# Multiplications of ones into unread PSUM columns in front of 24 waits of TensorE in a decoder layer

### What does this kernel compute?

```python
def decoder_layer(x, conv4_buf, lru_h0, conv31_buf, mem_k, mem_v, p):
    x = x + FFN_RES * rmsnorm(swiglu(rmsnorm(x, p['g_ff1_pre']), p['ff1_w_gate'], p['ff1_w_up'], p['ff1_w_down']), p['g_ff1_post'])
    mix, new_conv4, new_h, new_conv31 = token_mixer(rmsnorm(x, p['g_mix_pre']), conv4_buf, lru_h0, conv31_buf, p)
    x = x + rmsnorm(mix, p['g_mix_post'])
    x = x + rmsnorm(memory_attention(rmsnorm(x, p['g_mem_pre']), mem_k, mem_v, p['w_q'], p['w_o']), p['g_mem_post'])
    x = x + FFN_RES * rmsnorm(swiglu(rmsnorm(x, p['g_ff2_pre']), p['ff2_w_gate'], p['ff2_w_up'], p['ff2_w_down']), p['g_ff2_post'])
    return x, new_conv4, new_h, new_conv31

def token_mixer(h, conv4_buf, lru_h0, conv31_buf, p):
    z = h @ p['w_in']
    z_x, z_g, z_v, z_gate = jnp.split(z, [D_LRU, 2 * D_LRU, 2 * D_LRU + D_CONV], axis=-1)
    xc, new_conv4 = causal_dwconv(z_x, conv4_buf, p['lru_conv_w'], p['lru_conv_b'])
    lru, new_h = rg_lru(xc, lru_h0, p['lru_w_a'], p['lru_b_a'], p['lru_w_x'], p['lru_b_x'], p['lru_lambda'])
    y_lru = jax.nn.gelu(z_g) * lru
    glu = z_v * jax.nn.sigmoid(z_gate)
    c, new_conv31 = causal_dwconv(glu, conv31_buf, p['conf_conv_w'], p['conf_conv_b'])
    y_conf = jax.nn.silu(layernorm(c, p['conf_ln_g'], p['conf_ln_b']))
    out = jnp.concatenate([y_lru, y_conf], axis=-1) @ p['w_out']
    return out, new_conv4, new_h, new_conv31
```

### What does the change do?

`unread` issues matmuls of the 128x128 tile of ones by itself into columns 384 to 511 of a PSUM bank that TensorE holds at that point. No instruction reads these columns there. The table gives the number of such matmuls at each of 24 places, 374 in all; each place stands ahead of a wait of TensorE for ScalarE or VectorE. Four of the places lie in the first sums of the first pass. At one place, the sum ahead of f1 of half a in the first pass, a wait for ScalarE's `yrstd_ln` is put in front as well. All else stays.

```diff
--- before.py
+++ after.py
@@ -94,6 +94,13 @@
 T0 = {"a": [0, 640, 1280], "b": [384, 1024, 1664]}
 S_IN, S_OUT = 0, 1
 PARTS = ((0, 256), (256, 384))
+SPARE = {
+    ("sum", "f0", "a", 0): 26, ("sum", "f0", "a", 2): 22, ("sum", "f0", "b", 0): 20, ("sum", "f0", "b", 1): 12, ("lr", 0, "a", 7): 8,
+    ("cv", 0, "b", 7): 18, ("lr", 0, "b", 7): 38, ("back", 0, "a", 2): 10, ("back", 0, "a", 4): 8, ("back", 0, "a", 5): 8,
+    ("back", 0, "a", 7): 8, ("ysum", 0, "at", "a"): 10, ("sum", 0, "f1", "a"): 40, ("lr", 1, "a", 7): 11, ("lr", 1, "b", 6): 22,
+    ("ln", 1, "a"): 10, ("y", 1, "a", 0): 6, ("back", 1, "a", 2): 12, ("back", 1, "a", 4): 8, ("back", 1, "b", 4): 15,
+    ("lr", 2, "b", 6): 22, ("cv4", 2, "b", 7): 14, ("back", 2, "a", 2): 18, ("back", 2, "a", 4): 8,
+}
 NTAP = 9
 SELW = 32
 BACKW = 32
@@ -457,6 +464,11 @@
 
                 return ps[banks.take(pe, name, BANKS, sig, *event)]
 
+            def unread(b, *site):
+
+                for _ in range(SPARE.get(site, 0)):
+                    pe.matmul(b[:, W:512], ones[:, :], ones[:, :], start=True, stop=True)
+
             def group(out, pairs):
                 n = len(pairs)
                 for k, (l, m) in enumerate(pairs):
@@ -468,6 +480,11 @@
                 for d in range(8):
                     if d:
                         yield
+                    if (si, tag) == (0, "f0"):
+                        unread(ps[0], "sum", tag, g.sid, d)
+                    if d == 0 and ("sum", si, tag, g.sid) in SPARE:
+                        pe.wait_ge(*act_norm("yrstd_ln", si, PREV[tag], g.sid))
+                        unread(ps[g.stat], "sum", si, tag, g.sid)
                     pe.wait_ge(*act_norm("sq", si, tag, g.sid, d))
                     ins = pe.matmul(ps[g.stat][:, :n], ones[:, :], g.hT[:, d, :n], start=(d == 0), stop=(d == 7))
                 ins.then_inc(*pe_norm.up("sum", si, tag, g.sid))
@@ -496,6 +513,7 @@
 
             def postsum(si, tag, g):
                 n = n_out(g.sid, si, tag)
+                unread(ps[g.stat], "ysum", si, tag, g.sid)
                 pe.wait_ge(*dve_norm("yadd", si, tag, g.sid, 7))
                 pe.matmul(ps[g.stat][:, :n], ones[:, :], g.xcb[:, :n], start=True, stop=True).then_inc(*pe_norm.up("ysum", si, tag, g.sid))
 
@@ -584,6 +602,7 @@
                 m = pr // 4
                 tp = [slab(si, "mx", "tp", c, i) for i in range(3)]
                 b = bank(("cv4", si, sid, c), act_mix, "xc", si, sid, c)
+                unread(b, "cv4", si, sid, c)
                 pe.wait_ge(*dve_mix("zx", si, sid, c))
                 for k in range(4):
                     ins = pe.matmul(b[:, :pr], tp[2][:, (4 + k) * 128:(5 + k) * 128], g.Zx[c % 2][:, k:k + pr], start=(k == 0), stop=(k == 3))
@@ -593,6 +612,7 @@
                 ins.then_inc(*pe_mix.up("cv4", si, sid, c))
                 yield
                 b = bank(("cv", si, sid, c), dve_mix, "cv", si, sid, c)
+                unread(b, "cv", si, sid, c)
                 pe.wait_ge(*dve_mix("ys" if n > pr else "y", si, sid, c))
                 bv = b[:, :n].rearrange("p (g j) -> p g j", g=4)
                 for f in range(4):
@@ -615,6 +635,7 @@
                 if si == 0 and sid == "a" and c == 0:
                     pe.wait_ge(*in_wlru("wlru"))
                 b = bank(("lr", si, sid, c), act_mix, "tr", si, sid, c)
+                unread(b, "lr", si, sid, c)
                 pe.wait_ge(*act_mix("xcb", si, sid, c))
                 pe.matmul(b[:, :n], wlru[:, c, 0, :], g.xcb[:, :n], start=True, stop=True).then_inc(*pe_mix.up("lr", si, sid, c))
                 b = bank(("li", si, sid, c), act_mix, "ti", si, sid, c)
@@ -626,6 +647,7 @@
                 sv = slab(si, "mx", "out", d)[:, :].rearrange("p (k f) -> p k f", k=16)
                 if k0 == 0:
                     bank(("y", si, "mx", sid, d), act_norm, "yg", si, "mx", sid, d)
+                    unread(ps[bank_of["y", si, "mx", sid, d]], "y", si, sid, d)
                 if d == 0:
                     pe.wait_ge(*dve_mix("ylru", si, sid, k1 - 1))
                 b = ps[bank_of["y", si, "mx", sid, d]]
@@ -669,6 +691,7 @@
                 jn = n // 4
                 if si == 0 and sid == "a":
                     pe.wait_ge(*in_back("back"))
+                unread(ps[g.stat], "ln", si, sid)
                 for i in range(2):
                     pe.wait_ge(*dve_mix("cq", si, sid, i))
                     ins = group(ps[g.stat][:, 128 * i:128 * i + jn], [(alike[:, :], groups(g.cq[i][:, k, :n])[:, f, :]) for f in range(4) for k in range(2)])
@@ -680,6 +703,7 @@
                 for d in range(8):
                     yield
                     b = bank(("conf", si, sid, d), act_mix, "conf", si, sid, d)
+                    unread(b, "back", si, sid, d)
                     pe.wait_ge(*dve_mix("t", si, sid, d))
                     for p in range(4):
                         for f in range(4):
```

### What did one profiled run look like?

One profiled execution on the slowest core, in us unless ns is written; L12 is line 12 of the kernel. 1 busy time (PEld: TensorE's weight loads), 2 busy tenths in 40 slices (PEclk: granted clock), 3 DMA queues, 4 the chain that ended last, 5 costly groups with the idle time before them and its releaser, 6 DMA issues.

```text
span 1808.2 us, 41699 instructions; the slowest of 8 cores (1801.5 to 1808.2 us)
## 1 busy us (share of the span) xinstructions
PE 1736.2 (96%) x14657; PEld 1131.7 (63%) x14657; DVE 896.3 (50%) x2156; ACT 930.3 (51%) x1821; POOL 224.0 (12%) x427
## 2 busy tenths in 40 slices
PE   6999999899899999999979999999999998999998
PEld 3665666555577776677746666666666665555666
DVE  2221678875532252167876622252127688754215
ACT  3312577776642342268987721251236788774123
POOL 2010111101111111012100001011010110000100
PEclk9999999999899999999999999999999999999999
DMA  9995889937999999689967748496655996552743
GB/s 189 180 154 94 146 130 169 153 52 120 194 170 172 168 195 163 103 135 159 170 113 129 129 72 129 73 194 98 102 98 84 163 156 111 94 80 39 126 85 100
DMA packets 71066, 234.60 MB, mean 130 GB/s; under 512 B 8528, under 2 KB 14800, under 8 KB 70096
## 3 DMA queue, kind: packets, MB, share of 16 engines
q0 software_dynamic: 60528, 210.59, 72.2%
q1 hardware_dynamic: 10336, 21.32, 4.0%
HBM read 428.16 MB, written 13.38 MB: 244 GB/s over the span
## 4 chain that ended last, share of the span: by engine, by line
PE 89%; DVE 4%; issue 3%; ACT 3%; DMA 1%; DVEq 0%; POOL 0%; ACTq 0%; POOLq 0%
PE ps L463 56%; PE ps L541 16%; PE ps L645 4%; PE ps L602 3%; PE ps L472 2%; PE ps L489 2%; PE ps L506 1%; PE ps L589 1%; DMA TX_b<-x_in 1%; PE ps L578 1%; PE ps L607 1%; PE ps L619 0%; ACT L199 0%; DVE yg_a L1143 0%; PE ps L686 0%
## 5 line engine op out<-in xcount | busy, mean ns | idle before, releaser
L463 PE MATMUL ps<-yg_a,ring 128*128 128x384 bf16 x2976 | 517.3, 327 | 1.3 <-DMA ring<-wgu 1.3
L463 PE MATMUL ps<-yg_b,ring 128*128 128x384 bf16 (+1 forms) x2976 | 462.3, 308 | 0.8 <-ACT Cp_b L899 0.5
L463 PEld LDWEIGHTS ps<-yg_a,ring 128*128 128x128 bf16 x2976 | 289.8, 98 | 190.3 <-issue 5.4
L463 PEld LDWEIGHTS ps<-yg_b,ring 128*128 128x128 bf16 x2976 | 289.3, 98 | 144.6 <-issue 2.0
L899 ACT ACTIVATE Cp_b<-ps 128x384 f32<-128x384 f32 (+1 forms) x132 | 59.0, 455 | 243.3 <-PE ps L463 207.8
L1179 DVE TENSOR_TENSOR big_b<-Cp_b,ps 128x384 bf16<-128x384 f32 (+1 forms) x132 | 66.0, 507 | 230.2 <-PE ps L463 169.7
L1179 DVE TENSOR_TENSOR big_a<-Cp_a,ps 128x384 bf16<-128x384 f32 x132 | 72.0, 552 | 216.6 <-PE ps L463 159.0
L541 PE MATMUL ps<-big_a,ring 128*128 128x384 bf16 x1056 | 177.9, 326 | 0.0
L199 ACT ACT_TABLE_LOAD x137 | 175.8, 1283 | 3.5 <-PEq L254 1.1
L899 ACT ACTIVATE Cp_a<-ps 128x384 f32<-128x384 f32 x132 | 63.8, 490 | 205.9 <-PE ps L463 178.5
L541 PEld LDWEIGHTS ps<-big_a,ring 128*128 128x128 bf16 x1056 | 103.1, 98 | 66.7
(11 more groups left out here) (323 smaller groups left out, 2421.5 us busy)
## 6 DMA issues: line engine op xcount, KB each, us to landing
ring<-wgu POOLq DMA_DIRECT2D x132, 512.0 KB, 10.5
ring<-wd POOLq DMA_DIRECT2D x66, 512.0 KB, 7.2
ring<-win POOLq DMA_DIRECT2D x48, 512.0 KB, 10.4
ring<-taps POOLq DMA_DIRECT2D x48, 512.0 KB, 13.5
ring<-wout POOLq DMA_DIRECT2D x24, 512.0 KB, 9.4
ring<-kTs POOLq DMA_DIRECT2D x16, 512.0 KB, 12.0
ring<-vs POOLq DMA_DIRECT2D x16, 512.0 KB, 10.8
ring<-taps POOLq DMA_DIRECT2D x24, 256.0 KB, 10.5
```

The lines of the kernel that those rows point to most:

```text
L463: ins = pe.matmul(out, l, m, start=(k == 0), stop=(k == n - 1))
```

### How long did it take before?

| what | value |
|---|---|
| time, median of 3 runs | 1815.81 us (1812.81 to 2043.86) |
| profiled execution, its own time | 1809.72 us |
| its span, slowest core (core 1) | 1808.2 us (cores 1801.5 to 1808.2) |
| mean granted TensorE clock, core 1 (all cores) | 0.989 (0.986 to 0.989) |
| PE (TensorE) busy | 1736.2 us, 96% |
| DVE (VectorE) busy | 896.3 us, 50% |
| ACT (ScalarE) busy | 930.3 us, 51% |
| share of PE in the chain that ended last | 89% |
| of DVE, of issue, of ACT | 4%, 3%, 3% |

### Did it help?

Change in run time: +0.84%.

The changed kernel took 1830.12 us, median of 5 runs (1826.97 to 1938.59), against 1814.45 us for the kernel before, median of 5: a ratio of 1.0084 with a 95% interval of 1.0072 to 1.0097, slower by about 15 us. In the profiled execution the spans of the eight cores were 1815.4 to 1829.5 us, on average 1822.8 against 1805.5. The added matmuls are L470.

The account below looks back on a forecast made before the run. TensorE, 96% busy and 89% of the chain, was taken to bound the kernel. A clock gain of 8 to 10 us less 2 to 3 us of delay, net about 7 us off 1815.8, gave 1809 us, range 1800 to 1818.

Parts of the forecast that it names:

- the sum: Whole-kernel estimate: 8 to 10 us gained from the clock, 2 to 3 us of delay, net about 7 us off.
- The 80 at the start run while the input is still loading: First sums of the first pass: the 80 added matmuls run during the input load, leaving 294 matmuls, 17 us, to hide.
- 8 to 10 us of real gain from the clock: Clock drops behind TensorE's waits: about 15 us lost near the table's places, of which 8 to 10 us is really gained.
- the drops shown: Clock drops at 360, 476 to 484, 920 to 928 and 1520 to 1524 us, losing 10.6 us of full-rate time.
- Where a wait is shorter than its entry, 2 to 3 us: Places behind the start: waits hide most of 17 us of added matmuls; the rest delays TensorE by 2 to 3 us.
- The strongest way to the other side: Added matmuls too sparse: drops stay or move, a quarter to a half of 17 us delays; about 1822 us, no separate chance.

### Why was the prediction wrong?

The forecast was 1809 us, slightly faster than 1815.8; the kernel took 1830.1 us, 0.84% slower, outside the range of 1800 to 1818 us and on the other side.

**The main cause was not in the sum.** The added matmuls shifted the 16 KB blocks in which TensorE's instructions arrive, 256 to a block, and TensorE then waited for instructions in the mixers. On average a core waited 16.1 us that way instead of 4.8. On core 1 each of these waits of over 0.4 us, before and after, ends 1.2 to 1.6 us behind the landing of an instruction packet and stands at instruction 186 or 187 modulo 256. At the 119 block boundaries of the changed kernel on that core without such a wait, the packet had landed a median of 9.9 us before. With 48 more added matmuls at the start, which makes 128 there or exactly 256 instructions, the blocks of the first mixer stood where they had stood, and the kernel took 1813.7 us, 1.0005 of the kernel before in place of 1.0084: 14 us less for more work. Taking the start's matmuls out did the same, 1813.3 us. Against that kernel the changed one waited 11.2 us longer for instructions on the average core and lost 9.2 us more to the lower clock, and its mean span was 16.2 us longer. Keeping nothing but the start's matmuls cost a factor of 1.0047, 8.5 us, although the rest of TensorE's stream was that of the kernel before.

The Trainium skill, Runtime: NRT & Kernel Launch, "Instruction fetch mechanics", says that instructions are refilled in 16 KiB blocks of 256 and that crossing a boundary is "mostly hidden". The trace agrees on the size (128 packets, 2.10 MB) and on most of the boundaries: core 1 shows 8 waits of over 0.4 us at 128 blocks. But the 8 cost 0.6 to 2.8 us each, so here the measurement decides.

**"The 80 at the start run while the input is still loading", so cost nothing: wrong.** Their own time is indeed hidden: with nothing but them added, the matmuls at 240 us started no later than before. Their 160 instructions are not: they moved every later block boundary. About half of the loss arose between 240 and 340 us, where nothing else of the change acts.

**"8 to 10 us of real gain from the clock": about right for the 20 other places, and the change did not get it.** Without the start places the average core lost 10.0 us to the lower clock instead of 21.5, 11.5 us less. TensorE's busy time rose by 9.8 us there (1736.6 to 1746.4) for 16.8 to 21.2 us of added work, so 7 to 11 us came back. In the change as made it still lost 19.2: the waits for instructions let the clock fall at new places, such as 264 to 272 us, where the granted clock was 0.74 and 0.83 behind an idle time of 1.99 us. Nor did every drop stand behind a wait for VectorE or ScalarE, as the prediction had it: the one near 330 us of the kernel before (0.72 at 328 to 332 us on core 1) follows waits for instructions of 1.85 and 1.28 us. And TensorE was busy not only at 480 and 1520 us in the drops shown, but also 3.90 of 4 us at 924 to 928.

**"Where a wait is shorter than its entry, 2 to 3 us": too small, it is 8 to 12.** The 294 matmuls behind the start take about 57 ns each, 16.8 us, while TensorE's waits for other engines shrank only by 8.8 us, from 41.8 to 33.0. That leaves 8 us; the busy records, which count each group's tail and the matmuls at the lower clock too, put the added time at 21.2 us, and that leaves 12. A run agrees: with one column in place of 128 at these 20 places the average core lost 10.7 us more to the clock, and the time did not change (1812.5 against 1813.3 us, both without the start's matmuls, each within 0.1% of the kernel before). The columns take back what they give. So with the shift of the blocks left out the change is worth nothing, not the 7 us forecast.

**The strongest way to the other side lacked the main cause.** It named clock drops that stay or move, and matmuls that outlast their waits by a quarter to a half of 17 us, 1822 us in all. The outlasting was even larger, 8 to 12 us, but without the start's matmuls the clock paid for it and the kernel took 1813.3 us. Drops did move, but several of them behind waits for instructions. And with all 374 matmuls over one column, 25 ns each instead of 56, the kernel still took 1825.6 us.

What stays open: how long one block takes to arrive, and so how dense a block must be to run dry. On core 1 of the changed kernel the blocks that ended in a wait of over 0.4 us took TensorE 5.2 to 8.0 us, against a median of 14.3 us, but two of 5.6 and 5.7 us ended without one. In these stretches the core's DMA engines were busy with weights throughout (share 1.03 to 1.10 at 260 to 272 us), but no run here took that load away. It was not tried either whether smaller entries at the 20 places would leave a net gain.

### What carries over to other kernels?

Instructions added to an engine's stream can have a second price beside their time: they shift the instruction blocks of everything behind them. Where an idle time put down to issue (the engine waited for nothing that the profile shows) falls inside a group that needs no new data, count instructions from one such wait to the next; if the distance is a multiple of 256, add or remove filler where the engine idles anyway, up to a whole block, before blaming or crediting the change itself. Here that was worth 14 of 15 us. And filler that holds the clock is only worth its columns while it is no longer than the wait on every core: compare its whole time with how much the waits shrank, not with how long they were.

### What did the runs show of the hardware?

- Waits for instructions held TensorE up by up to 3.5 us at a block boundary in the changed kernel (core 2; 2.8 us on core 1), and by up to 4.1 us with the added matmuls over one column (core 3). Before the change they already cost 4.8 us per core, 0.3% of the time.
- Two streams that differ only in 160 instructions within the first 18 us differ by 0.47% in time.
- An added matmul of ones followed the one before it by 56 ns over 128 columns and by 25 ns over one, at the full clock.
- Matmuls over one column did not hold the clock up (0.981 to 0.988 with all 374, 0.985 to 0.990 with the 294), while the 294 over 128 columns gave 0.991 to 0.995.
